# Group C of an eight-core encoder step: masks and bias added by VectorE on the way to SBUF, and the weights turned one item later

## The chip, the cores and the metric

The kernel runs on all 8 cores of one Trainium2 chip, the same program on each core with its own data; no core waits for another. The metric is the device time in microseconds of the slowest core. TensorE (PE in the rows) multiplies, VectorE (DVE), ScalarE (ACT) and GpSimd (POOL) work elementwise, SyncE (SP) issues transfers.

## What is computed

One step of a transformer layer with four kinds of attention (groups A to D, four heads each), for a prompt of 1024 rows and for 8 samples of 16 rows. Group C is differential attention: each head has two score maps, and the second, softmaxed, is subtracted from the first.

```python
s = jnp.einsum('bqhmd,bkhmd->bmhqk', qb.astype(jnp.float32), kf) * scale
s = s + _t5_bias(table, qp, k_pos, SWA_HEADS, T5_HEADS)
mask = (k_pos[None, :] // CHUNK) <= (qp[:, None] // CHUNK)
p = jax.nn.softmax(jnp.where(mask, s, NEG_INF), axis=-1)
w = p[:, 0] - lam * p[:, 1]
return jnp.einsum('bhqk,bkhd->bqhd', w, vf).astype(v.dtype)
```

The outputs are the normed rows, the new keys and values of every group and the log gates.

## The kernel before

Each core owns 128 prompt rows and one sample's 16 rows. It projects keys and values of all 1040 rows, group after group in the order A, C, D, B, and its own queries. The projections take three float32r products per float32 product (`three`, lines 1059 to 1062), from high and low parts of weights and rows.

One list, `schedule()`, sets the order of the work, and every engine walks the same list and does its own part of each step: `V` and `K` are products of values and keys (24 matmuls each), `Q` of queries, `S` score maps, `X` and `X2` the softmax, `T` turning weights through TensorE into a `turned` bank, `O` weights times values, `W` the split of a weight tile, `F` and `FT` sums of the log gates. `merge` lays the attention steps of one group between the projections of the next: a step with tick t comes after the t-th product. `attention_steps` (line 146) is given three tables per group: the ticks of scores, of turns and of outputs, by unit. In group C a unit is one head (0 to 3, both maps) and unit 4 is the sample part. So V, D, 3 below means the third tile of values of group D, and K, D, 0, 1 the second quarter of the first half of its keys.

Two PSUM banks (`projected0` and `projected1`) take all results of V, K, Q, F and O in turn. A product begins only when the result two before it in that list has been read out (`bank_free`, line 1044). ScalarE reads out the values (`values_out`, line 704), VectorE reads out keys, queries, F and O (`keys_out`, `queries_out`, `outputs`). Two further tensors of 1024 columns (`scores0`, `scores1`) hold the score maps, one of each head's maps in each.

For a unit of group C, TensorE (`scores`) makes both maps, line 1206, and then adds onto them, with matmuls against the identity: the slot mask (line 1216), the mask of the other 512 columns (line 1217) and the bias of the last 256 columns (line 1219). VectorE takes the negated maximum of each map (line 921), ScalarE exponentiates each out of PSUM into the tile `work` and sums it (line 745), and VectorE joins the two (lines 949 to 957). Eight transposes (line 1233) turn the result, ScalarE copies it out (line 767), and line 1251 weighs the values. GpSimd prepares `bias_tiles` (line 577), puts the own-block mask of the group into `mask_rows` (line 604), and around the end of group C copies the sample's new keys (line 535), loads what group B needs (lines 513 to 569) and writes the slot row of the gate sums (lines 643 and 646), for which the first scores of group D wait.

## Time and profile before

| | us |
|---|---|
| median of 3 runs | 455.38 (454.58 to 457.71) |
| the profiled execution, its own time | 455.42 |
| its span on the slowest core, core 2 | 453.6 |
| spans of the eight cores | 445.2 to 453.6 |
| outside the span (455.42 - 453.6) | 1.8 |
| busy on core 2, share of the span: TensorE, VectorE, ScalarE, GpSimd | 95%, 35%, 28%, 12% |

The span is the time from the first to the last instruction of a core. All stages named below are read on core 2, in microseconds from the start of its span. Group C's scores run between about 147 and 206; the products among them are those of group D.

### The profile page before, as it was taken

How to read it: one execution, taken by the hardware profiler on the slowest of the kernel's cores; microseconds unless marked ns; L12 is line 12 of the kernel's file. 1: busy time of each engine (PE TensorE's matmuls, PEld its weight loads, DVE VectorE, ACT ScalarE, POOL GpSimd, SP SyncE). 2: the span in 40 equal slices, each digit the busy share in tenths (PEclk: the TensorE clock that was granted, in tenths of full speed). 3: DMA queues.
4: the chain of work that ended last, by engine and by line, in shares of the span. 5: the costliest groups of instructions: out<-in, count | busy, mean ns of one | idle time of the engine just before them, and what ended most of it. 6: DMA issues, size and time to landing. Idle time of an engine off the chain costs nothing. (4 is left out here: it accounts for less than half of the span.)

```text
span 453.6 us, 8223 instructions; the slowest of 8 cores (445.2 to 453.6 us)
## 1 busy us (share of the span) xinstructions
PE 429.6 (95%) x3469; PEld 401.1 (88%) x3469; DVE 156.9 (35%) x324; ACT 125.4 (28%) x272; POOL 52.9 (12%) x70
## 2 busy tenths in 40 slices
PE   8898999999999999999989969999999999999993
PEld 7798999898999888799967858999999999999992
DVE  3567354546453542353333324332111100000024
ACT  4564240737221434122224323322111100000022
POOL 0011654200122000100452000000000000000002
PEclk9898999999999999999989998999999999999998
DMA  7973988410034010003400189567888828788501
GB/s 198 282 260 90 298 271 201 146 48 0 14 126 163 6 46 1 15 1 140 156 14 7 54 226 366 192 200 261 269 261 274 285 94 284 267 263 296 185 1 52
DMA packets 25924, 71.60 MB, mean 158 GB/s; under 512 B 3648, under 2 KB 9896, under 8 KB 25888
## 3 DMA queue, kind: packets, MB, share of 16 engines
q1 hardware_dynamic: 22672, 64.79, 43.8%
q0 software_dynamic: 2976, 6.22, 4.7%
q8 instruction: 28, 0.46, 0.4%
q10 hardware_dynamic: 240, 0.07, 0.1%
q14 instruction: 8, 0.07, 0.0%
HBM read 69.43 MB, written 3.32 MB: 160 GB/s over the span
## 5 line engine op out<-in xcount | busy, mean ns | idle before, releaser
L1060 PE MATMUL projected<-w_values_hi,x_hi 128*128 128x256 f32 (+3 forms) x240 | 70.8, 295 | 5.2 <-DVE x_lo L813 2.7
L1061 PE MATMUL projected<-w_values_lo,x_hi 128*128 128x256 f32 (+3 forms) x240 | 68.8, 287 | 0.0
L1062 PE MATMUL projected<-w_values_hi,x_lo 128*128 128x256 f32 (+3 forms) x240 | 68.6, 286 | 0.0
L1584 PE MATMUL scores<-h_times_gain,weight_ring 128*128 128x144 f32 x512 | 63.3, 286 | 0.5 <-DVE h_times_gain L1543 0.5
L1584 PE MATMUL scores<-hidden,weight_ring 128*128 128x144 f32 x512 | 63.0, 286 | 0.8 <-ACT hidden L1518 0.8
L1584 PEld LDWEIGHTS scores<-hidden,weight_ring 128*128 128x128 f32 x512 | 62.8, 190 | 1.0 <-ACT hidden L1518 1.0
L1584 PEld LDWEIGHTS scores<-h_times_gain,weight_ring 128*128 128x128 f32 x512 | 62.9, 190 | 0.7 <-DVE h_times_gain L1543 0.7
L1060 PE MATMUL projected<-x_hi,w_keys_hi 128*128 128x260 f32 x192 | 55.1, 287 | 0.0
L1062 PE MATMUL projected<-x_hi,w_keys_lo 128*128 128x260 f32 x192 | 54.2, 282 | 0.0
L1061 PE MATMUL projected<-x_lo,w_keys_hi 128*128 128x260 f32 x192 | 54.2, 282 | 0.0
L1060 PEld LDWEIGHTS projected<-w_values_hi,x_hi 128*128 128x128 f32 (+1 forms) x240 | 43.5, 181 | 7.9 <-issue 2.9
L1061 PEld LDWEIGHTS projected<-w_values_lo,x_hi 128*128 128x128 f32 (+1 forms) x240 | 43.8, 182 | 0.8
L1062 PEld LDWEIGHTS projected<-w_values_hi,x_lo 128*128 128x128 f32 (+1 forms) x240 | 43.8, 182 | 0.7
L1060 PEld LDWEIGHTS projected<-x_hi,w_keys_hi 128*128 128x128 f32 x192 | 36.1, 188 | 0.4 <-DVE queries_turned L879 0.2
L1061 PEld LDWEIGHTS projected<-x_lo,w_keys_hi 128*128 128x128 f32 x192 | 36.2, 188 | 0.0
L1062 PEld LDWEIGHTS projected<-x_hi,w_keys_lo 128*128 128x128 f32 x192 | 36.1, 188 | 0.0
L1550 DVE SCALAR_TENSOR_TENSOR hidden_relu<-scores,rms 128x144 f32<-128x144 f32 x32 | 9.7, 307 | 47.7 <-PE scores L1584 47.7
L1498 POOL TENSOR_SCALAR x_own<-h_times_gain,gain_columns 128x144 f32<-128x144 f32 x2 | 1.5, 752 | 192.2 <-DVE h_times_gain L1561 192.2
L1521 ACT ACTIVATE x_own<-scores 128x144 f32<-128x144 f32 x8 | 2.3, 290 | 77.3 <-PE scores L1584 77.3
L1554 DVE TENSOR_TENSOR h_turned<-scores,h_turned 128x144 f32<-128x144 f32 x8 | 2.5, 308 | 61.3 <-PE scores L1584 61.3
L1518 ACT ACTIVATE hidden<-hidden_relu 128x144 f32<-128x144 f32 x32 | 10.1, 322 | 47.4 <-DVE hidden_relu L1550 47.4
L874 DVE TENSOR_TENSOR keys_turned<-projected,x_rstd 128x260 f32<-128x260 f32 (+1 forms) x21 | 9.0, 428 | 31.9 <-PE projected L1062 31.5
(236 smaller groups left out, 604.4 us busy)
## 6 DMA issues: line engine op xcount, KB each, us to landing
weight_ring<-w_up SPq DMA_DIRECT2D x32, 512.0 KB, 4.8
weight_ring<-w_down SPq DMA_DIRECT2D x32, 512.0 KB, 5.5
weight_ring<-w_v SPq DMA_DIRECT2D x8, 512.0 KB, 3.8
work<-x_rows SPq DMA_DIRECT2D x8, 512.0 KB, 10.8
weight_ring<-w_q SPq DMA_DIRECT2D x8, 512.0 KB, 6.8
weight_ring<-w_out SPq DMA_DIRECT2D x8, 512.0 KB, 10.1
weight_ring<-w_ple_gate SPq DMA_DIRECT2D x8, 512.0 KB, 6.0
weight_ring<-w_k SPq DMA_DIRECT2D x6, 512.0 KB, 6.1
```

The source lines that it names most:

```text
L874: nc.vector.tensor_tensor(KT[BUF[g]][:, j, lo:hi], bank(step)[:, 0:hi - lo], rstd[:, lo:hi], ALU.mult).then_inc(read_sem(step), 1)
L1060: nc.tensor.matmul(out, ah, bh, start=first, stop=False)
L1061: nc.tensor.matmul(out, ah, bl, start=False, stop=False)
L1062: return nc.tensor.matmul(out, al, bh, start=False, stop=last)
L1498: nc.gpsimd.tensor_scalar(sg[:, d, :], y[:, d, :], gains[:, G_FIN + d:G_FIN + d + 1], None, ALU.mult).then_inc(y_gain, 1)
L1518: nc.scalar.activation(hid[:, f, :], up[:, f % 4, :], ACT.Square).then_inc(hid_done, 1)
L1521: nc.scalar.activation(sg[:, d, :], product_bank(("gate", d)), ACT.Sigmoid).then_inc(product_read(("gate", d)), 1)
L1550: nc.vector.scalar_tensor_tensor(up[:, f % 4, :], product_bank(("up", f)), 0.0, r[:, 0, :], ALU.max, ALU.mult).then_inc(product_read(("up" ...
L1554: nc.vector.tensor_tensor(h[:, d, :], product_bank(step), h[:, d, :], ALU.add).then_inc(product_read(step), 1)
L1584: last = nc.tensor.matmul(product_bank(step), w[:, (k % KD) * P:(k % KD) * P + P], operand[:, k, :], start=k == 0, stop=k == blocks - 1)
```

## The change

It does four things. Group C's heads 0 to 3 lose the mask and bias matmuls on TensorE: the maps are full when the score products are done. VectorE copies each map out of PSUM into `work` in two instructions, one that adds the key mask to columns 0 to 767 and one that adds the bias to columns 768 to 1023, and takes the maxima from `work`; ScalarE exponentiates in place in `work`. GpSimd adds the mask of the last two blocks to the bias tiles once per kernel, and no longer sets group C's own-block mask; the slot and mask tiles become one tile, `key_masks`. And the ticks of group C's turns go from 3, 6, 9, 12, 15 to 4, 7, 10, 13, 16, those of its outputs from 7, 13, 16 to 9, 15, 17. The sample unit keeps its path.

```diff
-    c = attention_steps("C", {0: 0, 1: 3, 2: 6, 3: 9, 4: 12}, {0: 3, 1: 6, 2: 9, 3: 12, 4: 15}, {0: 7, 2: 13, 4: 16})
+    c = attention_steps("C", {0: 0, 1: 3, 2: 6, 3: 9, 4: 12}, {0: 4, 1: 7, 2: 10, 3: 13, 4: 16}, {0: 9, 2: 15, 4: 17})
...
-            mask = sb("mask_rows", [P, 4 * P], F32R)
+            key_masks = sb("key_masks", [P, SEQ], F32R)
+            slots, mask = key_masks[:, 0:4 * P], key_masks[:, 4 * P:SEQ]
...
                        nc.gpsimd.tensor_tensor(bias[:, :, :], bias[:, :, :], far.unsqueeze(2).broadcast_to((P, 4, 2 * P)), ALU.subtract).then_inc(bias_done[g], 1)
+                        pool.wait_ge(bias_done[g], 1)
+                        pool.wait_ge(mask_in, 64)
+                        for n, part in enumerate((mask[:, 2 * P:3 * P], own_masks[:, 0, :])):
+                            b = bias[:, :, n * P:n * P + P]
+                            nc.gpsimd.tensor_tensor(b, b, part.unsqueeze(1).broadcast_to((P, 4, P)), ALU.add).then_inc(bias_done[g], 1)
...
                         for m, dst in enumerate((probs(g, u), second(g, u))):
                             act.wait_ge(c_max, 2 * u + m + 1)
+                            if u < SAMPLE:
+                                nc.scalar.activation(dst, dst, ACT.Exp, bias=nmax[:, n, m:m + 1], accum_out=sums[:, n, m:m + 1]).then_inc(c_exp, 1)
+                                continue
...
-                    if g == "C":
+                    if g == "C" and u < SAMPLE:
+                        near = SEQ - 2 * P
+                        probs_free(dve, g, u)
+                        if u == 0:
+                            dve.wait_ge(mask_in, 64)
+                            dve.wait_ge(bias_done[g], 3)
+                        for m, dst in enumerate((probs(g, u), second(g, u))):
+                            scores_full(dve, g, u, m)
+                            nc.vector.tensor_tensor(dst[:, 0:near], scores_of(g, u, m)[:, 0:near], key_masks[:, 0:near], ALU.add).then_inc(c_masked, 1)
+                            nc.vector.tensor_tensor(dst[:, near:], scores_of(g, u, m)[:, near:], bias[:, u, :], ALU.add).then_inc(score_read_sem(g, u, m), 1)
+                        for m, dst in enumerate((probs(g, u), second(g, u))):
+                            dve.wait_ge(c_masked, 2 * u + m + 1)
+                            scores_read(dve, g, u, m)
+                            nc.vector.tensor_reduce(nmax[:, n, m:m + 1], dst, AX.X, ALU.max, negate=True).then_inc(c_max, 1)
...
-                            nc.tensor.matmul(scores_of(g, y, m)[:, cols], QT[x][rows, y // 2, 0:P], KT[x][rows, y // 2, cols], start=True, stop=False, skip_group_check=True)
+                            last = nc.tensor.matmul(scores_of(g, y, m)[:, cols], QT[x][rows, y // 2, 0:P], KT[x][rows, y // 2, cols], start=True, stop=g == "C", skip_group_check=True)
+                            if g == "C" and cols.start:
+                                last.then_inc(s_full, 1)
                     if g == "C":
-                        pe.wait_ge(bias_done[g], 1)
+                        return
...
-                        if g == "C":
-                            last = nc.tensor.matmul(out[:, SEQ - 2 * P:SEQ], ident, bias[:, y, :], start=False, stop=True, skip_group_check=True)
```

TensorE at the scores of unit 3 and what follows them, up to the first three matmuls of K, D, 0, 1. Before (L1206 scores, L1233 turns of unit 2, L1134 to L1136 the step F, L1060 to L1062 keys):

```order
L1206 MATMUL scores<-keys_turned,queries_turned 128x512 x4
L1216 MATMUL scores<-slot_mask_rows,identity_rounded 128x512
L1217 MATMUL scores<-mask_rows,identity_rounded 128x512
L1219 MATMUL scores<-bias_tiles,constants_in_sbuf 128x256
L1216 MATMUL scores<-slot_mask_rows,identity_rounded 128x512
L1217 MATMUL scores<-mask_rows,identity_rounded 128x512
L1219 MATMUL scores<-bias_tiles,constants_in_sbuf 128x256
L1233 MATMUL turned<-constants_in_sbuf,work 128x128 x8
L1134 MATMUL projected<-gate_log_sums_before,ones 128x44
L1135 MATMUL projected<-gate_log_masked,constants_in_sbuf 128x40
L1136 MATMUL projected<-gate_log,constants_in_sbuf 128x4
L1060 MATMUL projected<-x_hi,w_keys_hi 128x260
```

and with the change (L1232 scores, L1277 the output of heads 0 and 1, L1160 to L1162 the step F, L1086 keys):

```order
L1232 MATMUL scores<-keys_turned,queries_turned 128x512 x4
L1277 MATMUL projected<-weights_turned,values 64x128 x16
L1160 MATMUL projected<-gate_log_sums_before,ones 128x44
L1161 MATMUL projected<-gate_log_masked,constants_in_sbuf 128x40
L1162 MATMUL projected<-gate_log,constants_in_sbuf 128x4
L1086 MATMUL projected<-x_hi,w_keys_hi 128x260
```

The six adding matmuls are gone, the turn of unit 2 now stands after this product, and the output of heads 0 and 1, which stood two products earlier, now stands between the scores and F: O, F and the product take three banks in a row.

VectorE at the same place, from the read-out of K, D, 0, 0. Before:

```order
L874 TENSOR_TENSOR keys_turned<-projected,x_rstd 128x260 [waits keys_values_stored0,projection_full]
L921 TENSOR_REDUCE row_max_negated<-scores 128x1 [waits scores_full] x2
L1017 COPY fcum_columns<-projected 128x32 [waits projection_full]
L1018 COPY fcum_columns_sample<-projected 128x12
L874 TENSOR_TENSOR keys_turned<-projected,x_rstd 128x260 [waits keys_values_stored0,projection_full]
```

and with the change (L1010 reads out the output of heads 0 and 1):

```order
L883 TENSOR_TENSOR keys_turned<-projected,x_rstd 128x260 [waits keys_values_stored0,projection_full]
L935 TENSOR_TENSOR work<-scores,key_masks 128x768 [waits scores_full,turn_full]
L936 TENSOR_TENSOR work<-scores,bias_tiles 128x256
L935 TENSOR_TENSOR work<-scores,key_masks 128x768 [waits scores_full]
L936 TENSOR_TENSOR work<-scores,bias_tiles 128x256
L940 TENSOR_REDUCE row_max_negated<-work 128x1 [waits scores_read1,diff_masked]
L940 TENSOR_REDUCE row_max_negated<-work 128x1 [waits scores_read0,diff_masked]
L1010 COPY heads_turned<-projected 128x128 [waits projection_full]
L1043 COPY fcum_columns<-projected 128x32 [waits projection_full]
L1044 COPY fcum_columns_sample<-projected 128x12
L883 TENSOR_TENSOR keys_turned<-projected,x_rstd 128x260 [waits keys_values_stored0,projection_full]
```

Four additions stand ahead of the two maxima, and the read-out of the output stands behind all six.

VectorE at the end of group C, up to the gate sums of FT. Before (L986 reads out the sample's output, L861 splits a weight tile, L1023 belongs to FT):

```order
L986 COPY heads_turned<-projected 128x2x16
L861 TENSOR_TENSOR w_values_lo<-weight_ring,w_values_hi 128x4x256
L874 TENSOR_TENSOR keys_turned<-projected,x_rstd 128x260 x2
L1023 SCALAR_TENSOR_TENSOR w_keys_hi<-scores,w_keys_hi 4x512 x2
```

and with the change:

```order
L870 TENSOR_TENSOR w_values_lo<-weight_ring,w_values_hi 128x4x256
L883 TENSOR_TENSOR keys_turned<-projected,x_rstd 128x260
L1012 COPY heads_turned<-projected 128x2x16
L883 TENSOR_TENSOR keys_turned<-projected,x_rstd 128x260
L1049 SCALAR_TENSOR_TENSOR w_keys_hi<-scores,w_keys_hi 4x512 x2
```

Between the sample's output and FT there were two key products; there is one now.

## Rows read from the trace of the kernel before

**Rows 1.** Busy time by stretch: length; PE, PEld, DVE, ACT, POOL; granted clock; DMA
```profile
160.00:170.00 10.00, 10.00 (x70) 8.31 (x70) 4.78 (x6) 4.52 (x10) 0.00 (x0) 1.00 0.10 39
```

**Rows 2.** Timeline of TensorE, scores of unit 0: start us, us, instruction
```profile
147.60 1.99 PE L1206 MATMUL scores<-keys_turned,queries_turned 32*128 32x512 f32 x8
149.51 0.50 PE L1216 MATMUL scores<-slot_mask_rows,identity_rounded 128*128 128x512 f32 x1
...
151.52 0.28 PE L1061 MATMUL projected<-w_values_lo,x_hi 128*128 128x260 f32 x1
```

**Rows 3.** Timeline of VectorE, unit 0 and the first output
```profile
150.71 2.36 DVE L921 TENSOR_REDUCE row_max_negated<-scores 128x1 f32<-128x1024 f32 x2 [5.46 <-PE scores L1219]
...
183.64 0.29 DVE L984 COPY heads_turned<-projected 128x128 f32<-128x128 f32 x1 [0.70 <-PE projected L1251]
```

**Rows 4.** Timeline of ScalarE, unit 0 and the value tile behind it
```profile
152.03 1.12 ACT L745 ACTIVATE work<-scores,row_max_negated 128x1024 f32<-128x1024 f32 x1 [3.70 <-DVE row_max_negated L921]
...
154.13 0.20 ACT L745 ACTIVATION_READ_ACCUMULATOR work<-scores,row_max_negated 128x1 f32 x1
...
154.65 0.47 ACT L716 ACTIVATE values<-projected,x_rstd_columns 128x256 f32<-128x256 f32 x1
```

**Rows 5.** Groups by line and shape, VectorE and ScalarE: count, busy us, mean ns
```profile
L945 DVE TENSOR_TENSOR work<-scores,work 128x1024 f32<-128x1024 f32 x4 | 4.9, 1224 | 0.1
L874 DVE TENSOR_TENSOR keys_turned<-projected,x_rstd 128x260 f32<-128x260 f32 x20 | 8.6, 428 | 30.5 <-PE projected L1062 30.2
L822 DVE TENSOR_REDUCE x_squares_sums<-work 128x1 f32<-128x1024 f32 x4 | 4.9, 1213 | 0.0
L921 DVE TENSOR_REDUCE row_max_negated<-scores 128x1 f32<-128x1024 f32 x8 | 9.4, 1220 | 20.4 <-PE scores L1219 20.4
L955 DVE TENSOR_SCALAR work<-work,second_map_factor 128x1024 f32<-128x1024 f32 x4 | 3.0, 754 | 0.1
L861 DVE TENSOR_TENSOR w_values_lo<-weight_ring,w_values_hi 128x1024 fp32r<-128x1024 f32 x8 | 12.0, 1500 | 3.2 <-ACT w_values_hi L696 3.2
L738 ACT ACTIVATE work<-work 128x1024 f32<-128x1024 f32 x4 | 4.2, 1060 | 0.1
L736 ACT ACTIVATE work<-scores 128x1024 f32<-128x1024 f32 x4 | 4.1, 1015 | 4.2 <-PE scores L1217 4.2
```

**Rows 6.** Timeline of TensorE: later units of group C, turns, first output, F
```profile
160.16 1.99 PE L1206 MATMUL scores<-keys_turned,queries_turned 32*128 32x512 f32 x8
...
163.96 1.04 PE L1233 MATMUL turned<-constants_in_sbuf,work 128*128 128x128 f32 x8
164.75 0.37 PE L1060 MATMUL projected<-w_values_hi,x_hi 128*128 128x260 f32 x1
...
181.63 1.97 PE L1251 MATMUL projected<-weights_turned,values 128*64 128x128 f32 x32 [0.35 <-ACT weights_turned L767]
...
194.03 0.32 PE L1134 MATMUL projected<-gate_log_sums_before,ones 128*128 128x44 f32 x2
...
194.81 0.39 PE L1060 MATMUL projected<-x_hi,w_keys_hi 128*128 128x260 f32 x1
```

**Rows 7.** Timeline: GpSimd's bias of C, its end of C; TensorE's scores of D
```profile
126.43 1.89 POOL L577 TENSOR_TENSOR bias_tiles<-bias_tiles,constants_in_sbuf 128x1024 f32<-128x1024 f32 x1
...
219.35 0.56 POOL L513 DMA_DIRECT2D sample_keys_turned<-cache_k_B  x1 [14.69 <-PE projected L1262]
...
221.37 1.95 POOL L569 DMA_DIRECT2D sample_added_B<-bias_rows_repeated  x4
225.50 0.20 POOL L535 COPY sample_keys_turned<-keys_turned 128x16 f32<-128x16 f32 x1 [2.17 <-DVE keys_turned L874]
...
230.88 2.95 PE L1206 MATMUL scores<-keys_turned,queries_turned 64*128 64x512 f32 x8 [1.88 <-POOL w_keys_lo L646]
```

**Rows 8.** Busy time by stretch, core 2 and then core 4 (columns as in rows 1)
```profile
230.00:240.00 10.00, 9.04 (x45) 6.16 (x46) 4.21 (x7) 2.74 (x5) 3.27 (x3) 0.83 0.01 2
...
230.00:240.00 10.00, 9.92 (x72) 7.67 (x68) 4.56 (x7) 4.30 (x9) 3.51 (x4) 1.00 0.01 2
```

More of the change, by code:

```diff
@@ L378, in encoder @@
             a_abs, a_exp, a_ln, a_sp, a_sum = (sem("stick_" + n) for n in ("abs", "exp", "ln", "softplus", "summed"))
-            c_max, c_rec, c_fac = sem("diff_max"), sem("diff_recip"), sem("diff_factor")
+            c_masked, c_max, c_exp, c_rec, c_fac = sem("diff_masked"), sem("diff_max"), sem("diff_exp"), sem("diff_recip"), sem("diff_factor")
             d_max = sem("forget_max")
@@ L562, in bias_tiles @@
                     else:
-                        pool.wait_ge(s_full, SCORES["C", SAMPLE - 1, 1] + 1)
+                        for m in range(2):
+                            scores_read(pool, "C", SAMPLE - 1, m)
                     at = P - 1
@@ L597, in scale_heads, with change_mask @@
                     nc.gpsimd.tensor_scalar(heads_c, heads_c, dg_column[:, :], None, ALU.mult).then_inc(h_normed, 1)
-                def change_mask(g):
-                    before = GROUPS[GROUPS.index(g) - 1]
-                    pool.wait_ge(s_full, SCORES[before, SAMPLE - 1, maps_of(before) - 1] + 1)
+                def change_mask():
+                    pool.wait_ge(s_full, SCORES["A", SAMPLE - 1, 0] + 1)
                     pool.wait_ge(mask_in, 64)
-                    nc.gpsimd.tensor_copy(mask[:, 3 * P:], own_masks[:, "CD".index(g), :]).then_inc(mask_set, 1)
+                    nc.gpsimd.tensor_copy(mask[:, 3 * P:], own_masks[:, 1, :]).then_inc(mask_set, 1)
                 def attention_inputs():
@@ L652, in pool_steps @@
                         finish_bias("B")
-                    elif kind == "X" and step[2] == SAMPLE and step[1] in "AC":
-                        change_mask("C" if step[1] == "A" else "D")
+                    elif kind == "X" and step[2] == SAMPLE and step[1] == "A":
+                        change_mask()
                     elif kind == "CN":
@@ L741, in attend @@
                     elif g == "C":
-                        probs_free(act, g, u)
+                        if u == SAMPLE:
+                            probs_free(act, g, u)
                         for m, dst in enumerate((probs(g, u), second(g, u))):
                             act.wait_ge(c_max, 2 * u + m + 1)
+                            if u < SAMPLE:
+                                nc.scalar.activation(dst, dst, ACT.Exp, bias=nmax[:, n, m:m + 1], accum_out=sums[:, n, m:m + 1]).then_inc(c_exp, 1)
+                                continue
                             nc.scalar.activation(dst, scores_of(g, u, m), ACT.Exp, bias=nmax[:, n, m:m + 1],
@@ L917, in attend @@
                     n = UNITS[g, u]
-                    if g == "C":
+                    if g == "C" and u < SAMPLE:
[12 more added lines that the diff above has]
+                            nc.vector.tensor_reduce(nmax[:, n, m:m + 1], dst, AX.X, ALU.max, negate=True).then_inc(c_max, 1)
+                    elif g == "C":
                         for m in range(2):
@@ L946, in attend_on @@
                     elif g == "C":
-                        for m in range(2):
-                            scores_read(dve, g, u, m)
+                        if u < SAMPLE:
+                            dve.wait_ge(c_exp, 2 * u + 2)
+                        else:
+                            for m in range(2):
+                                scores_read(dve, g, u, m)
                         nc.vector.reciprocal(rec[:, n, :], sums[:, n, :]).then_inc(c_rec, 1)
@@ L1198, in scores @@
                     pe.wait_ge(rounded, 1)
-                    if g != "A":
-                        pe.wait_ge(mask_set, "CD".index(g) + 1)
+                    if g == "D":
+                        pe.wait_ge(mask_set, 1)
                     halves_of = (slice(0, 4 * P), slice(4 * P, SEQ))
@@ L1216, in scores @@
                             nc.tensor.matmul(out[:, halves_of[0]], ident_r[:, :], slots[:, :], start=False, stop=True, skip_group_check=True)
-                        last = nc.tensor.matmul(out[:, halves_of[1]], ident_r[:, :], mask[:, :], start=False, stop=g != "C", skip_group_check=True)
-                        if g == "C":
-                            last = nc.tensor.matmul(out[:, SEQ - 2 * P:SEQ], ident, bias[:, y, :], start=False, stop=True, skip_group_check=True)
+                        last = nc.tensor.matmul(out[:, halves_of[1]], ident_r[:, :], mask[:, :], start=False, stop=True, skip_group_check=True)
                         last.then_inc(s_full, 1)
```

3 lines of the change are left out of this document (1 added, 2 removed).

## The prediction

> **What bounds the kernel now.** I read the page's busy times first, where TensorE is ahead of every other engine by far (the table of the time before has the shares). Then the busy times by stretch: where group C's scores stand, TensorE is busy all of the time at a granted clock of 1.00, VectorE less than half [rows 1]. So in this stage the end moves by what TensorE's own work takes, plus every gap that appears in it. Then the timelines of the three engines over one unit, which give the length of each step and the room between them, and last the end of group C, where TensorE waits 1.88 us for GpSimd [rows 7].
>
> Lengths on TensorE. Unit 0's scores begin at 147.60 and the adding matmuls at 149.51, so the score products alone hold TensorE for 1.91 us. The next product is under way with its second matmul at 151.52, so it began one step of 0.12 earlier, at 151.40: with the additions the step takes 3.80 us [rows 2]. From 151.40 to unit 1's scores at 160.16 lie three products, 2.92 us each (0.12 a matmul) [rows 2, 6]. A turn takes 0.79 (163.96 to 164.75), the output of two heads 1.97, F 0.78 (194.03 to 194.81) [rows 6].
>
> **What is removed.** Six adding matmuls a unit: 3.80 - 1.91 = 1.89 us, four units, 7.56 us. All of it lies on TensorE's path, as rows 1 shows no gap. The first output waited 0.35 us for a copy of the turned weights [rows 6]; it is now two products later, so this goes too: -0.35.
>
> **What VectorE takes on.** The trace has no addition of 768 or 256 columns out of PSUM. The nearest rows have the same form (PSUM and SBUF in, SBUF out, float32): 1.224 us for 1024 columns, 0.428 for 260 [rows 5]. Between them a column costs (1224 - 428) / 764 = 1.04 ns, which gives 0.957 and 0.424 us. The two maxima of 1.22 us take 2.36 together [rows 3], so back to back each begins 0.08 before the one ahead ends. Four additions: 2 x (0.957 + 0.424) - 4 x 0.08 = 2.44 us. Bounds: as fast as the one-input operation in SBUF (0.754 for 1024), scaled, 2.44 falls to about 1.6; as slow as the splits average (1.500 for 1024, the same operation where it meets other work), it rises to about 3.1 [rows 5]. I take 2.44, because its form is the same and VectorE is alone there (GpSimd is at 0.00 in rows 1). A maximum from SBUF takes 1.213 against 1.220 from PSUM: no gain. An exponential from SBUF costs 0.045 more (1.060 against 1.015) [rows 5].
>
> The Trainium skill ("VectorE: DVE Perf Modes", section on the fixed extra latency of SBUF-source operations) gives VectorE 58 fixed cycles from SBUF and 120 from PSUM, which is 0.065 us less for each maximum that now reads SBUF. By it the sum below would be 0.26 us better, 0.13 at each of the two stalls; the rows show 0.007 less for each, and I go by them.
>
> **One unit's chain, counted from the start of its scores.** Map 0 is full at about 1.6 (1.99 less the last pair of the eight matmuls, about 0.4). Additions to 4.04, first maximum to 5.26, second to 6.40. The first exponential begins 0.10 after its maximum (150.71 + 1.22, then 152.03), at 5.36 [rows 3, 4]; from there to the second read of the accumulator were 2.10 us (154.13 - 152.03), now 2.19: 7.55. Then the read itself and the value tile queued behind it on ScalarE, some 0.7 us: the tile is out at 8.25. Before it was out at 154.65 + 0.47 = 155.12, that is 7.52 [rows 4].
>
> TensorE wants that bank when the second product behind the scores has ended.
> - Unit 0: wanted before at 3.80 + 2 x 2.92 = 9.64, 2.1 us of cover. Now wanted at 1.91 + 5.84 = 7.75, and free at 8.25: a stall of **+0.5 us**.
> - Units 1 and 2: the moved turn now lies between the two products, so the bank is wanted at 7.75 + 0.79 = 8.54. Covered by 0.3 us: 0. The turn's copies now stand behind the value tile on ScalarE, not ahead of it, so they don't lengthen the chain.
> - Unit 3: the new ticks put the output of heads 0 and 1 and F behind these scores, and K, D, 0, 1 needs the bank of that output. It is wanted at 1.91 + 1.97 + 0.78 = 4.66. But VectorE reads it out behind the unit's four additions and two maxima, at 6.32 to 6.61 (0.29, rows 3). A stall of **+2.0 us**. Behind it TensorE's later wishes are late by the same 2 us, so nothing else waits there. Before, the bank wanted here was free long ago.
>
> **GpSimd.** It makes two more additions over 512 columns each, about what its 1024 columns took at 126.43, 1.89 us [rows 7], and one copy less. They end near 130, the first scores of C begin at 147.60: 0, and about 2 us if those 17 us of cover were gone. At the other end the sample's output moves one product closer to the last key product. GpSimd issues group B's loads behind that output, from 219.35 to 221.37 + 1.95 = 223.32, and copies the sample's keys at 225.50 [rows 7]. With one product less between, the keys would be ready for it at 225.50 - 2.92 = 222.58 in the same count, but GpSimd is free at 223.32: 0.74 late. The slot rows and group D's first scores hang on it, and they are already the ones that wait (1.88): **+0.8 us**, a wait of about 2.7. VectorE, with its queue at the end of C only reordered, and ScalarE take nothing from the path there; SP's loads of weights are issued as tiles are used and move along.
>
> **Sum.** -7.56 - 0.35 + 0.5 + 2.0 + 0.8 = -4.6 us against the profiled execution's 455.42 (0.04 above the median of the runs shown): 450.8. One term is left, the clock. After the 1.88 us wait core 2 shows a mean clock of 0.83 over ten microseconds, that is as much as 3.4 us at the lower level (1.2 instead of 2.4 GHz), and 1.7 us lost; core 4, with the same wait, shows 1.00 [rows 8]. These stand for three and five of the eight cores. The stall at unit 3 is a new one of that length: 3/8 x 1.7 = **+0.6**. Forecast **451.4 us**, own range 449.9 to 453.
>
> **The rivals.**
> 1. *The chain is shorter than I count.* With the additions at 1.6 the stall of unit 0 goes and that of unit 3 is 1.2, shorter than any wait after which rows 8 shows a lower clock: -7.56 - 0.35 + 1.2 + 0.8 = -5.9, 449.5 us. For it: the stalls are small differences of long sums. Against: both rows of the same form.
> 2. *The clock takes most of it.* The slowest core loses 1.7 us behind the stall at unit 3 and 1.7 more behind the longer wait ahead of group D: 450.8 + 3.4 = 454.2 us. For it: the slowest of eight is picked, and core 2 fell after such a wait. Against: core 4 did not [rows 8]. The Trainium skill ("TensorE: Matmul & The Clock Gate", Part 1) calls the throttled state the default that activity releases, so any stall is a chance of this loss; the trace agrees on core 2 and not on core 4.
> 3. *The other side: VectorE's additions become the pace of the stage.* If they take x longer than 2.44, each unit stalls: x in units 0 and 3, x - 0.3 in units 1 and 2, 4x - 0.6 in all. The splits' 1.500 gives x = 0.7 and 453.6 us. From x = 1.6 the stalls of units 0 to 2 come near the 1.88 after which the clock fell, two of them at 1.7 each: 5.8 + 3.4 = 9.2, 460.6 us, which is where slower by over 1% begins. The additions would have to take 4 us, 1.65 times what the rows say; nothing on VectorE or GpSimd stands in their way in this stretch [rows 1].
> 4. *The matmuls removed were not on the path.* They would have to run beside the scores; the starts in rows 2 and rows 6 leave no room for that. I give it nothing of its own.
>
> **How the numbers follow.** Forecast 0.61, rival 1 0.15, rival 2 0.17, rival 3 0.07. One per cent, about what a measurement of this kernel can tell from no change, is 4.55 us, and the line is at 450.8, inside the forecast's own range: I count 0.25 of its 0.61 below it and 0.36 above. Rival 1 adds 0.14 to faster and 0.01 to same, rival 2 all of its 0.17 to same. Faster 0.39, same 0.54, slower 0.07. The range reaches to rival 1 less the scatter of the runs at the lower end, 448.3, and beyond rival 2 to 455 at the upper.
>
> **What would show it.** Right: no adding matmul in group C; starts of its scores 1.9 us + 3 products apart plus the stall; 0.957 and 0.424 us on the two additions; a gap of about 0.5 us on TensorE before the third product behind unit 0, ended by ScalarE's value tile; about 2.0 us before K, D, 0, 1, ended by VectorE's copy of the output; 2.7 instead of 1.88 before group D's scores, ended by GpSimd. Wrong: no gap before K, D, 0, 1 (then 2 us faster), gaps in units 1 and 2 (then the chain is longer than I count), or the scores' starts no closer than before.

## The result, and the profile after

| | us |
|---|---|
| kernel before, median of 20 runs | 456.44 |
| changed kernel, median of 20 runs | 453.69 |
| ratio, changed to before | 0.9953, 95% interval 0.9935 to 0.9971 |
| the profiled execution of the changed kernel | 452.74 |

The change makes the kernel 0.5% faster, about 2.1 us, which is within 1%. The forecast was 451.4 against 455.42, a ratio of 0.991, outside the interval. Rival 2, where the clock takes most of the gain, stood at 454.2, a ratio of 0.997. The measurement lies between the two: on the scale of 455.42 it is 453.3, just outside the forecast's own range (449.9 to 453) and inside the outer one (448.3 to 455). The medians in the table take in a few executions in a slower state of the chip, and the ratio, like all ratios below, is of the others alone.

Span and mean clock of each core, changed kernel:

```profile
core 0: 450.9 us, clock 0.978
core 1: 447.4 us, clock 0.984
core 2: 448.8 us, clock 0.978
core 3: 449.2 us, clock 0.981
core 4: 449.7 us, clock 0.985
core 5: 444.0 us, clock 0.992
core 6: 450.4 us, clock 0.984
core 7: 443.0 us, clock 0.991
```

The stages below are read on core 2 again. TensorE around the scores of units 0 and 3 (start us, us, instruction, and in brackets the idle time ahead and what ended it):

```profile
142.75 1.99 PE L1232 MATMUL scores<-keys_turned,queries_turned 32*128 32x512 f32 x8
144.67 0.39 PE L1086 MATMUL projected<-w_values_hi,x_hi 128*128 128x260 f32 x1
144.89 0.28 PE L1087 MATMUL projected<-w_values_lo,x_hi 128*128 128x260 f32 x1
...
150.41 0.28 PE L1088 MATMUL projected<-w_values_hi,x_lo 128*128 128x260 f32 x1
151.45 0.39 PE L1086 MATMUL projected<-w_values_hi,x_hi 128*128 128x260 f32 x1 [0.75 <-ACT values L721]
151.68 0.28 PE L1087 MATMUL projected<-w_values_lo,x_hi 128*128 128x260 f32 x1
...
178.03 1.99 PE L1232 MATMUL scores<-keys_turned,queries_turned 32*128 32x512 f32 x8
179.94 1.97 PE L1277 MATMUL projected<-weights_turned,values 128*64 128x128 f32 x32
...
185.10 0.39 PE L1086 MATMUL projected<-x_hi,w_keys_hi 128*128 128x260 f32 x1 [2.31 <-DVE heads_turned L1010]
...
186.42 0.42 PE L1087 MATMUL projected<-x_lo,w_keys_hi 128*128 128x260 f32 x1
186.64 0.42 PE L1088 MATMUL projected<-x_hi,w_keys_lo 128*128 128x260 f32 x1
```

Against rows 2 and rows 6: the adding matmuls are gone, and two waits are there that weren't, ended by the two instructions that the prediction named. Behind the second one the matmuls of a product, 0.28 us and a step of 0.12 elsewhere, take 0.42 and a step of 0.22.

The matmuls of the scores and of the output stand in these rows as two records each: x8 are the four matmuls of a unit's scores, x32 the sixteen of an output. Those of a product stand as one.

VectorE in the same two units:

```profile
144.87 0.96 DVE L935 TENSOR_TENSOR work<-scores,key_masks 128x768 f32<-128x768 f32 x1 [4.47 <-PE scores L1232]
145.74 0.41 DVE L936 TENSOR_TENSOR work<-scores,bias_tiles 128x256 f32<-128x256 f32 x1
146.07 0.95 DVE L935 TENSOR_TENSOR work<-scores,key_masks 128x768 f32<-128x768 f32 x1
...
147.27 2.33 DVE L940 TENSOR_REDUCE row_max_negated<-work 128x1 f32<-128x1024 f32 x2
...
180.11 0.96 DVE L935 TENSOR_TENSOR work<-scores,key_masks 128x768 f32<-128x768 f32 x1 [0.88 <-PE scores L1232]
...
182.52 2.33 DVE L940 TENSOR_REDUCE row_max_negated<-work 128x1 f32<-128x1024 f32 x2
184.77 0.28 DVE L1010 COPY heads_turned<-projected 128x128 f32<-128x128 f32 x1
```

The first addition begins 2.12 us after the scores (142.75 to 144.87), in unit 3 2.08; the four additions take 2.40 (144.87 to 147.27), and the copy of the output ends 7.02 after the scores' start (185.05 - 178.03).

ScalarE, unit 0, first exponential and the value tile:

```profile
148.51 1.15 ACT L752 ACTIVATE work<-work,row_max_negated 128x1024 f32<-128x1024 f32 x1 [5.03 <-DVE row_max_negated L940]
...
150.94 0.46 ACT L721 ACTIVATE values<-projected,x_rstd_columns 128x256 f32<-128x256 f32 x1
```

Groups by line and shape (count, busy us, mean ns):

```profile
L940 DVE TENSOR_REDUCE row_max_negated<-work 128x1 f32<-128x1024 f32 x8 | 9.3, 1208 | 0.0
...
L752 ACT ACTIVATE work<-work,row_max_negated 128x1024 f32<-128x1024 f32 x8 | 9.1, 1144 | 20.9 <-DVE row_max_negated L940 20.9
...
L681 ACT ACTIVATE work<-work 128x1024 f32<-128x1024 f32 x4 | 4.2, 1058 | 4.4 <-DMA work<-x_rows 4.4
...
L935 DVE TENSOR_TENSOR work<-scores,key_masks 128x768 f32<-128x768 f32 x8 | 7.6, 952 | 10.6 <-PE scores L1232 10.6
...
L936 DVE TENSOR_TENSOR work<-scores,bias_tiles 128x256 f32<-128x256 f32 x8 | 3.3, 414 | 0.0
```

0.952 and 0.414 us for the additions stood as 0.957 and 0.424 in the prediction, interpolated from rows 5.

Busy time by stretch behind the stall of unit 3, core 2 and then core 5, which waited 2.31 us too (length; PE, PEld, DVE, ACT, POOL; granted clock; DMA):

```profile
185.00:190.00 5.00, 4.90 (x28) 4.90 (x29) 0.53 (x4) 1.13 (x2) 0.00 (x0) 0.66 0.02 3
...
185.00:190.00 5.00, 4.39 (x37) 4.39 (x38) 1.88 (x8) 2.42 (x6) 0.00 (x0) 1.00 0.01 3
```

0.66 over five microseconds is 3.4 us at the lower of the two levels, 1.2 instead of 2.4 GHz: core 2 made 28 matmuls in that stretch. From the scores of unit 3 to those of the sample core 5 needs 16.77 us, core 2 18.29. Six of the eight cores look like core 2 (18.04 to 18.30).

GpSimd and TensorE where group D's scores begin:

```profile
218.81 0.23 POOL L535 COPY sample_keys_turned<-keys_turned 128x16 f32<-128x16 f32 x1
218.94 0.77 POOL L541 DMA_DIRECT2D k_D<-keys_turned  x1
...
222.08 1.16 POOL L651 TENSOR_SCALAR w_keys_lo<-key_masks 1x384 fp32r<-1x384 f32 x1
...
223.81 3.68 PE L1232 MATMUL scores<-keys_turned,queries_turned 64*128 64x512 f32 x8 [2.28 <-POOL w_keys_lo L651]
```

GpSimd now goes from its loads to the copy of the sample's keys without the wait of 2.17 us of rows 7: the loads are what makes it late. TensorE's wait is 2.28 us in place of 1.88.

### The profile page after: what moved, and what is told of

The parts are those of the page before. It is cut to its first block and busy times, and to the rows that moved or that the text cites. A ratio compares the mean times of both kernels' runs of the same rounds, so it can differ in the third digit from the quotient of the medians.

```text
span 450.9 us, 8182 instructions; the slowest of 8 cores (443.0 to 450.9 us)
## 1 busy us (share of the span) xinstructions
PE 422.0 (94%) x3437; PEld 394.8 (88%) x3437; DVE 167.9 (37%) x340; ACT 125.5 (28%) x272; POOL 56.1 (12%) x71
## 5 line engine op out<-in xcount | busy, mean ns | idle before, releaser
L1086 PE MATMUL projected<-w_values_hi,x_hi 128*128 128x256 f32 (+3 forms) x240 | 70.5, 294 | 6.5 <-DVE x_lo L822 3.8
L1086 PE MATMUL projected<-x_hi,w_keys_hi 128*128 128x260 f32 x192 | 56.2, 293 | 2.4 <-DVE heads_turned L1010 2.3
L1086 PEld LDWEIGHTS projected<-w_values_hi,x_hi 128*128 128x128 f32 (+1 forms) x240 | 42.8, 178 | 11.6 <-issue 5.7
L1086 PEld LDWEIGHTS projected<-x_hi,w_keys_hi 128*128 128x128 f32 x192 | 36.8, 192 | 3.3 <-DVE heads_turned L1010 2.4
```

What stands on the lines that cost most here:

```text
L1086: nc.tensor.matmul(out, ah, bh, start=first, stop=False)
```

## The experiments

Each is read by the same four distances on TensorE, taken from one profiled execution on all eight cores, besides its time. All are in microseconds; C is the first scores of group C, 3 those of its unit 3, s the sample's, FT the gate sums, D the first scores of group D. Where cores differ, it is by the clock, and the first figure is that of cores on which it held. "Fell" counts the cores that show a lower clock behind unit 3 (in e4, behind the wait ahead of the first output), and the last column those behind the wait for D.

| kernel | ratio to before (95%) | scores of C, steps | 3 to s | C to FT | FT to D | fell | at D |
|---|---|---|---|---|---|---|---|
| before | | 12.56, 13.41, 15.78 | 14.27 | 77.20 | 6.10 | 0 | 3 |
| the change | 0.9953 (0.9935 to 0.9971) | 11.78, 11.75, 11.75 | 16.77 or 18.04 to 18.31 | 73.07 or 74.4 to 74.6 | 6.48 | 6 | 2 |
| e1 copy first | 0.9887 (0.9867 to 0.9907) | 11.78, 11.76, 11.75 | 14.51 | 70.83 | 6.48 | 0 | 3 |
| e2 fill, 16 | 0.9960 (0.9947 to 0.9973) | 11.78, 11.76, 11.75 | 17.98 | 74.30 | 6.49 | 0 | 5 |
| e3 value first | 0.9947 (0.9927 to 0.9968) | 10.76, 11.62, 11.61 | 16.77 or 18.10 to 19.48 | 71.78 or 73.1 to 74.5 | 6.48 | 6 | 2 |
| e4 old ticks | 1.0023 (0.9995 to 1.0050) | 11.78, 12.72, 17.25 or 18.8 to 20.0 | 13.37 | 76.30 or 77.8 to 79.0 | 6.08 | 7 | 3 |
| e5 fill, 8 | 0.9913 (0.9891 to 0.9935) | 11.78, 11.75, 11.75 | 16.77 | 73.07 | 6.48 | 0 | 2 |
| e6 ticks alone | 0.9998 (0.9975 to 1.0022) | 12.56, 13.44, 13.41 | 16.38 | 76.82 | 6.38 | 0 | 8 |
| e7 sample back | 0.9959 (0.9940 to 0.9979) | 11.77, 11.75, 11.75 | 16.77 or 18.22 to 18.32 | 73.07 or 74.6 | 6.08 | 5 | 3 |
| e8 all three | 0.9846 (0.9819 to 0.9874) | 10.76, 11.62, 11.61 | 14.52 | 69.54 | 6.08 | 0 | 2 |
| e9 slots late | 0.9863 (0.9839 to 0.9888) | 11.78, 11.75, 11.74 | 16.77 or 18.05 to 18.32 | 73.07 or 74.3 to 74.6 | 4.19 | 6 | 0 |
| e10 all four | 0.9761 (0.9732 to 0.9791) | 10.76, 11.62, 11.61 | 14.52 | 69.54 | 4.19 | 0 | 0 |

**e1, the read-out of the output ahead of the maxima.** In unit 3 VectorE copies the output of heads 0 and 1 between its additions and its maxima.

```diff
+                        if u == SAMPLE - 1:
+                            outputs(g, 0)
                         for m, dst in enumerate((probs(g, u), second(g, u))):
                             dve.wait_ge(c_masked, 2 * u + m + 1)
...
-                    elif kind == "O":
+                    elif kind == "O" and step != ("O", "C", 0):
```

> The changed kernel, but VectorE reads out the output of heads 0 and 1 between the four additions and the two maxima of unit 3, not behind them. My theory (the loss is the stall of 2.3 us ahead of K, D, 0, 1 and the lower clock that follows it on most cores): the gap shrinks to about 0.2 us, the granted clock stays 1.00 behind it on all cores, from unit 0's scores to FT 71.0 us on every core (changed kernel 73.1 where the clock held, 74.3 to 74.6 where it fell), ratio to the kernel before 0.987. Rival (the clock falls there or later in any case, stall or not): only the 2.1 us of the gap come back, ratio 0.991. Rival (the missing gain is lost behind the attention stage): the distance shrinks, the ratio stays 0.995.

```profile
184.43 0.42 DVE L936 TENSOR_TENSOR work<-scores,bias_tiles 128x256 f32<-128x256 f32 x1
184.76 0.28 DVE L1012 COPY heads_turned<-projected 128x128 f32<-128x128 f32 x1
184.96 2.34 DVE L942 TENSOR_REDUCE row_max_negated<-work 128x1 f32<-128x1024 f32 x2
```

On core 2 the scores of this unit begin at 180.28 and the product K, D, 0, 1 at 185.10, with no idle time ahead of it that the timeline shows. The stage is 2.24 us shorter than in the change where the clock held (73.07 - 70.83), 3.5 to 3.8 shorter than where it fell, and no core fell. The ratio is 0.0066 better, 3.0 us. That is more than the stall alone, 0.0049, though the intervals don't part the two; the distances do. So the stall is VectorE's queue order, as the prediction had it, and on six of eight cores it costs more than its length.

**e2 and e5, the gap filled.** TensorE multiplies ones into a bank that is free, sixteen times in e2 and eight times in e5, between F and K, D, 0, 1. That is work added; nothing reads it.

```diff
                     elif kind == "F":
                         gate_sums(step)
+                        n = TURNS["T", "C", 1, 4]
+                        turn_read(pe, n)
+                        keep_clock(8, TB[n % 2][:, 0:P])
```

> The changed kernel with sixteen 128x128 matmuls of ones written to a free turned bank between F and K, D, 0, 1, where TensorE waits; nothing of the computation changes and the wait itself stays. My theory: the clock stays at 1.00 behind the wait on all cores, the distance from unit 0's scores to FT is 73.1 us on all of them, and the ratio to the kernel before is 0.992. Rival (the clock falls for another reason, or not because TensorE idles): as the changed kernel, 0.995, with six of eight cores at 74.3 to 74.6. If the sixteen take longer than the gap, the distance is longer by what they exceed it.

> The changed kernel with eight matmuls of ones instead of the sixteen of the fill run, behind F and ahead of K, D, 0, 1. Sixteen took 3.5 us (the distance from unit 3's scores to the sample's scores was 17.98 against 16.77, with a gap of 2.31 filled), so eight take about 1.75 and end inside the gap. Theory (the gap of 2.31 us lets the clock fall and that costs 1.5 us on the cores where it falls): distance 16.77 us on all eight cores, granted clock 1.00 behind it everywhere, a gap of about 0.55 us left, first scores of group C to FT 73.07 on all; ratio to the kernel before about 0.992 to 0.993, 0.3% better than the change. Rival (the clock falls for another reason than the gap): the fall is still there on some cores, distance 18.0 to 18.3 there, ratio 0.995.

Sixteen overran the gap by 1.21 us (17.98 - 16.77): the clock held on all eight cores, but what it gave back went into the surplus work, and the ratio is that of the change. So e2 shows the clock and not its price. Eight (sixteen records) end inside the gap (core 2):

```profile
186.16 2.05 PE L1146 MATMUL turned<-ones 128*128 128x128 f32 x16
188.54 0.39 PE L1086 MATMUL projected<-x_hi,w_keys_hi 128*128 128x260 f32 x1 [0.33 <-DVE heads_turned L1010]
```

```profile
185.00:190.00 5.00, 4.67 (x42) 4.24 (x37) 3.66 (x7) 2.38 (x4) 0.00 (x0) 1.00 0.01 3
190.00:195.00 5.00, 5.00 (x45) 5.00 (x44) 2.76 (x5) 1.08 (x2) 0.00 (x0) 1.00 0.00 0
```

The distance is 16.77 on all cores and the ratio 0.0040 better than the change's, 1.8 us, though TensorE does the same work at the same moment and eight matmuls more. That is the price of the clock on the slowest core: the intervals of the two just touch at 0.9935, so its size is loose, but its sign and place are in the distances of all cores.

**e3, the value tile ahead of the exponentials.** In units 0 to 2 ScalarE takes the step V in front of X. The rows are of core 0.

```diff
+                steps = list(steps)
+                for u, t in ((0, 1), (1, 4), (2, 7)):
+                    if ("X", "C", u) in steps:
+                        n = steps.index(("X", "C", u))
+                        assert steps[n + 1] == ("V", "D", t)
+                        steps[n], steps[n + 1] = steps[n + 1], steps[n]
```

> The changed kernel, but ScalarE reads out the value tile behind the scores of units 0, 1 and 2 ahead of the unit's exponentials, for which it waits anyway. My theory (the value tile queued behind the longer chain stalls TensorE): the gap of 0.75 us of unit 0 and those of about 0.3 us of units 1 and 2 go, the starts of the scores stand 10.7 us apart behind unit 0 and 11.5 behind units 1 and 2 (changed kernel: 11.75 each), 1.6 us less in all, ratio 0.992; the gap at unit 3 stays at 2.3. Rival (those units are paced by something else, such as the score maps' own release): 11.75 stays, ratio 0.995.

```profile
148.00 0.47 ACT L727 ACTIVATE values<-projected,x_rstd_columns 128x256 f32<-128x256 f32 x1
148.50 1.15 ACT L758 ACTIVATE work<-work,row_max_negated 128x1024 f32<-128x1024 f32 x1
```

The value tile is read while VectorE takes the maxima and delays the exponential by nothing (148.50 there, 148.51 above, with the scores at 142.74 and 142.75). The steps are as expected, 1.29 us less. The first of them shrinks by 1.02, though the wait that it had was shown as 0.75. Units 1 and 2, which had no wait that the profile shows, give 0.13 each. The time did not follow. Six cores fell behind the stall of unit 3, but six did in the change too, and only one fell deeper here (by 2.7 us), so the falls there don't account for it. The gain would be 0.0028, and the intervals of the two, each 0.002 to either side, can't exclude it. In e8, where the stall is gone, the same step is taken again.

**e4, the old ticks.** The masks and the bias are on VectorE as in the change, all ticks are as before.

```diff
-{0: 4, 1: 7, 2: 10, 3: 13, 4: 16}, {0: 9, 2: 15, 4: 17})
+{0: 3, 1: 6, 2: 9, 3: 12, 4: 15}, {0: 7, 2: 13, 4: 16})
```

> The changed kernel with the old ticks of group C's turns and outputs. My theory (ScalarE's copies of the turned weights stand behind the longer chain and ahead of the value tile): stalls of 0.75 us in unit 0, 1.2 in unit 1, about 3.4 ahead of the first output in unit 2 and 0.5 in unit 3, none of 2.3 at K, D, 0, 1, and 1.88 as before ahead of group D; -7.56 - 0.35 + 0.75 + 1.2 + 3.4 + 0.5 = -2.1, and 1.7 lost to the clock behind the stall of 3.4: ratio 0.999. Rival (the ticks only moved the stalls and are worth nothing): as the changed kernel, 0.995.

Core 4, on which the clock held:

```profile
178.78 1.97 PE L1277 MATMUL projected<-weights_turned,values 128*64 128x128 f32 x32 [3.60 <-ACT weights_turned L776]
...
193.94 0.39 PE L1086 MATMUL projected<-x_hi,w_keys_hi 128*128 128x260 f32 x1 [0.67 <-DVE fcum_columns_sample L1044]
```

The longer chain needs the later turns: with the old ones TensorE waits 3.60 us for the copies of the turned weights, and all that the matmuls gave is gone. It was dearer than I had expected (ratio 0.999): even on core 4 the way from C to D is only 0.9 us shorter than before (82.4 for 83.3), where 2.1 were expected, and a wait of 0.67 stands at K, D, 0, 1, where I had none.

**e6, the new ticks alone.** The kernel before with the new ticks, masks and bias on TensorE; the rows are of core 2.

> The kernel before with the new ticks alone; masks and bias stay on TensorE. Theory (the stall at unit 3 comes from VectorE's read-out of the output behind four additions and two maxima): the maps are full at 3.8 us, the maxima end at 6.2, the output is wanted to be read at 5.8 and F ends at 6.6, so the stall before K, D, 0, 1 is at most 0.2 us; units 0 to 2 have no stall; the 0.35 us in front of the first output goes; the wait ahead of group D's scores is 2.3 instead of 1.9. First scores of C to FT 77.20 - 0.35 + 0 to 0.2, so 76.8 to 77.1; ratio 0.999 to 1.001. Rival (the ticks alone make the stall): a gap of 2 us or more there and ratio 1.004 or above.

```profile
189.00 2.36 DVE L921 TENSOR_REDUCE row_max_negated<-scores 128x1 f32<-128x1024 f32 x2 [2.58 <-PE scores L1219]
191.81 0.29 DVE L984 COPY heads_turned<-projected 128x128 f32<-128x128 f32 x1 [0.45 <-PE projected L1251]
```

Here VectorE waits for the output, 0.45 us, where in the change the output waits for VectorE. No stall at K, D, 0, 1, and the stage up to FT is 0.38 us shorter than before. Of that the wait for D takes 0.28 back. The ticks are worth nothing alone; they cost nothing either, and e4 shows that VectorE's additions need them. Behind the wait for D, 2.19 us here, all eight cores fell.

**e7, the sample's turn and output at their old ticks**, 15 and 16.

> The changed kernel with the sample's turn and output at their old ticks (15 and 16). Theory (the sample's output one product closer to the end of group C leaves GpSimd 0.4 us late): the wait ahead of group D's scores is back at 1.9 from 2.3, FT to D's scores 6.1 from 6.5, everything ahead of it as in the change (stall of 2.31 at unit 3 too); ratio about 0.4 us, 0.1%, under the change's 0.9953. Rival (GpSimd is late for its own added work or for the DMA, wherever the sample stands): 2.3 stays.

FT to D is back at 6.08 and the wait at 1.88 to 1.91, on all cores. Of 0.4 us nothing can be seen in the ratio (0.9959 against 0.9953), and five cores fell behind the stall, as before.

**e8, all three mends.**

> Three mends together: VectorE's copy of the first output ahead of unit 3's maxima, ScalarE's value tile ahead of the exponentials in units 0 to 2, the sample's turn and output at their old ticks. If the three costs are separate and each is on TensorE's path: score distances 10.8, 11.6, 11.6; unit 3 to the sample 14.5; first scores of C to FT about 69.5 on all cores (70.83 - 1.29), and 6.1 from FT to D's scores (1.9 of wait); against the kernel before 77.20 + 6.10 = 83.3 now 75.6, 7.7 us less, ratio 0.983 to 0.985. Rival (part of it is given back, as the value tile's 1.29 us were in time): about 0.987, no better than the copy alone at 0.9887.

C to D is 75.62 us, expected 75.6, and the three add up. Against e1 the value tile and the sample give 1.29 + 0.40 = 1.69 us, 0.0037; the ratio moved by 0.0041, though the intervals overlap. So here the value tile's gain is in the time, as far as the intervals can tell.

**e9, the wait for the slot rows behind the score products.** Only the picker matmuls (L1243) read the rows that GpSimd writes; the products of keys and queries ahead of them don't. This is the change with that wait moved, on core 2.

```diff
                         evacuated(pe, ("FT",))
-                        pe.wait_ge(f_slots, 3)
...
+                    if g == "D":
+                        pe.wait_ge(f_slots, 3)
                     for _, y, m in lanes:
```

> The changed kernel with TensorE's wait for GpSimd's slot rows moved behind the eight score products of unit 0 of group D, ahead of the picker matmuls that read those rows. It tests the second place of the clock term: the wait ahead of group D's scores, 2.30 us, after which the clock fell on cores 2 and 4 of the change and on three cores of the kernel before. Theory (the clock falls behind gaps of about 2 us and not behind short ones): the products (1.9 us) run inside the wait, a gap of about 0.4 us stays behind them, no core shows a clock under 1.00 there, and 1.9 us go on every core; at unit 3 all is as in the change, with the fall on some cores. Ratio 0.9953 - 0.0042 = 0.991, or 0.989 where the slowest core also gets back the 1.5 us. Rival (the clock there falls for what comes after, the group D work): the fall stays on some cores, ratio 0.991 or above.

```profile
224.65 1.16 POOL L651 TENSOR_SCALAR w_keys_lo<-key_masks 1x384 fp32r<-1x384 f32 x1
```

```profile
224.10 1.99 PE L1231 MATMUL scores<-keys_turned,queries_turned 64*128 64x512 f32 x8
226.02 0.72 PE L1243 MATMUL scores<-w_keys_hi,head_picker 65*128 65x512 f32 x2
```

The score products run while GpSimd writes. The whole wait is gone, 2.29 us (6.48 to 4.19), and no gap of 0.4 is left, which I had expected: the picker matmuls begin 0.21 after GpSimd's end (225.81), where in the change the score products began 0.57 after it (223.24 to 223.81). What the 0.36 between the two is, was not tried. No core shows a lower clock there, and the stretch behind D's scores still is 218.6 us on the fastest cores, so nothing is given back. The ratio, 0.9863, is better than the 0.989 to 0.991 that I expected, and 0.0090 better than the change's, 4.1 us. 2.29 of it is the wait. The rest is of the size of a fall of the clock, and none is left at this place, but the intervals leave room for less; besides, only three cores fell at the third place told of below, six in the change, and that isn't this experiment's doing as far as anything shows.

**e10, all four together.**

> The three mends and the moved wait for the slot rows together. Both long gaps of TensorE around group C are gone. Expected: first scores of C to FT 69.55 on all cores, FT to group D's scores 4.2 (6.08 less 1.88), no lower clock in the stage on any core, and the stretch behind group D's first scores the shortest seen, 218.5 us less what moved, on all cores. Ratio: 0.9846 less 1.9 us (0.0042) and less up to 1.5 us of clock on the slowest core (0.003): 0.977 to 0.981. Rival (the slowest core is set by its late start or by the clock elsewhere, late in the kernel): 0.981 or above.

Core 0, the stage in two halves:

```profile
145.00:185.00 40.00, 39.94 (x313) 33.56 (x312) 27.18 (x46) 16.01 (x38) 2.15 (x4) 1.00 0.07 22
185.00:225.00 40.00, 40.00 (x361) 36.97 (x361) 17.90 (x34) 12.27 (x24) 11.24 (x15) 1.00 0.28 88
```

TensorE is busy for 79.94 of 80 us at the full clock. C to D is 73.73 us against 83.3 before, 9.6 less, and the ratio is 0.9761 (0.9732 to 0.9791), 2.4% or 10.9 us; just under the 0.977 to 0.981 that was expected. This version beats both kernels.

## Why the prediction was wrong

It named every wait that the profile shows, where it came and what ended it, and it had the ratio wrong by 0.4%, more than the measurement's uncertainty. What failed is the clock term, +0.6 us where 1.5 came on six of eight cores, and the sizes of the stalls, which came from one misread step: when the maps are full. The rest of the mechanism was right. Each term now has a measurement of its own, by the distances of the table, where the clock held:

| term | forecast | measured | from |
|---|---|---|---|
| adding matmuls | -7.56 | -7.28 | e6 to e8, C to FT |
| output's wait, by the ticks | -0.35 | -0.38 | before to e6 |
| stall of unit 0; units 1 and 2 | +0.5; 0 | +1.02; +0.26 | change to e3 |
| stall of unit 3 | +2.0 | +2.24 | change to e1 |
| wait ahead of D | +0.8 | +0.38 | before to the change |
| sum without the clock | -4.6 | -3.75 | C to D, 83.3 to 79.55 |
| clock | +0.6 | +1.5 on six of eight cores | change, core 5 against core 2 |
| sum | -4.0 | -2.2 | C to D, 83.3 to 81.1 |

-2.2 of 455.4 us is 0.48%, the measured 0.5%; that it fits so closely is in part luck, as the scatter told at the end shows. By the prediction's own steps:

**What bounds the kernel.** Right: each microsecond taken from or added to TensorE's row in this stage is in the distance. e10 removed 9.6 us of stage and the time fell by 10.9.

**What is removed.** Nearly right. A step of the scores shrank by 1.80 us (e6 to e8, 12.56 to 10.76) and not by 1.89. I had put the start of the next product at 151.40, one step ahead of the row at 151.52. The row ahead of it, of the kernel before, shows it at 151.21:

```profile
151.21 0.47 PE L1060 MATMUL projected<-w_values_hi,x_hi 128*128 128x260 f32 x1
```

Its first step is 0.31 and not 0.12, and after the change 0.22: the first matmul behind another kind of work costs a little either way, and what is saved is read between matmuls inside a product.

**VectorE's additions.** Right: 2.40 us for 2.44, and each duration within 0.01. The Trainium skill ("VectorE: DVE Perf Modes", section on the fixed extra latency) would have each maximum 0.065 us shorter out of SBUF; the rows have 1208 ns against 1220 [rows 5], so by this measurement the maxima gained 0.01 each, and the 0.26 us that the rule gives weren't there.

**One unit's chain.** The first step of it failed. I had map 0 full at 1.6, as if its matmuls ended 0.4 ahead of the last pair's; VectorE began at 2.12, behind all eight records. The single records show why: they start in pairs, one of each map, at 142.752 and 142.759, 143.286 and 143.292, 143.715 and 143.721, 144.144 and 144.151. The two maps are made side by side, and both are done with the last pair, at 144.73. The kernel before has the same pairs, so this could have been read from it. Whether map 0 would be full earlier with the matmuls in another order was not tried. The rest of the chain added up (4.52 from scores to the first maximum, 2.40 of it additions), less 0.1 because the exponential and the read-out overlap more than I counted: the value tile was out at 8.65 (151.40 - 142.75), forecast 8.25. TensorE's next matmul would have stood at 150.53, 7.78 after the scores, forecast 7.75.

**The stalls' prices.** Here is the second thing that was missed. The wait of unit 0 is shown as 0.75. But between the starts of the matmuls on its two sides lie 1.04 us in place of 0.12, which is 0.92, and the first step behind it is 0.23 in place of 0.12: 1.03, and e3 got back 1.02. The last matmul's own 0.28 us count as busy, of which 0.16 would lie under the next ones. And units 1 and 2 lost 0.13 each with no wait shown. 8.65 is 0.11 past the 8.54 at which I had put the want for the bank there, so the 0.3 of cover was eaten up.

**Unit 3.** Place and releaser right, and the price 2.24 for 2.0, by the same late start (the copy ended at 7.02, forecast 6.61). Here nothing comes on top of the wait shown, 2.31: ahead of it stand F's small matmuls and not a product.

**GpSimd.** Right in what makes it late (its loads), and too dear: 0.38 for 0.8. I counted the keys' copy as coming 0.74 behind its time and all else behind it unmoved. With its wait gone, the pause of 0.36 us between this copy and the store of k_D, which GpSimd still makes in e8 behind a copy that waited, went too: 218.81 + 0.23 to 218.94 shows none.

**The clock.** The term that failed most. I took from rows 8 that three cores of eight fall behind a wait of 1.88 us and lose 1.7 each, and set 3/8 of that. Behind the stall of unit 3 six of eight fell, and over the four kernels that have it (the change, e3, e7, e9) 23 of 32; the waits ahead of D, 1.88 to 2.32 us, brought a fall on 33 of 80 (all rows of the table but e9 and e10). And the metric is the slowest core, which a mean over the cores understates: a loss on six of eight cores counts almost in full. Rival 2 had this mechanism at 3.4 us, with one fall at each place on the slowest core; one fall of 1.5 is what came in the stage. The Trainium skill ("TensorE: Matmul & The Clock Gate", Part 1) calls the throttled state the default, which activity releases. The traces agree with that: eight matmuls in the gap held the clock on all cores.

**The rivals.** Rival 1 (no stall in unit 0) is refuted by the row at 151.45. Rival 3 (additions as the pace) too, its x is below zero. Rival 4 is refuted by e6 against e8: without the adding matmuls the stage is 7.28 us shorter. Rival 2 was right in kind and about half of it in size. The lower bound for the additions, 1.6, on which rival 1 stands, comes out as 1.4 if it is worked out as the upper one was (2.762 x 0.754 / 1.224 - 0.32); measured were 2.40, so nothing hangs on it.

What stays open: why this wait lets the clock fall on more cores than that ahead of D, where the lengths are alike. In both the engine had been busy for a long time; here small matmuls, F and the output, ran just ahead of it, there a product. And ahead of D the count itself goes from two cores of eight (e3, e5, 2.3 us) to all eight (e6, 2.19 us).

There is also a third place, in all kernels alike, some 40 us behind D's first scores, where TensorE waits for ScalarE ahead of scores of group B. In the kernel before, core 3 and then core 5:

```profile
265.14 0.70 PE L1193 MATMUL scores<-keys_turned,queries_turned 64*128 64x256 f32 x4 [1.25 <-ACT work L756]
...
271.14 1.22 PE L1193 MATMUL scores<-keys_turned,queries_turned 64*128 64x256 f32 x4 [2.59 <-ACT work L756]
```

The wait is 1.25 us on some cores and 1.8 to 5.3 on the others. Over the twelve kernels no core fell there behind 1.25 (24 of 96), and 58 of the other 72 did: four of eight in the kernel before, six in the change, three in e9, all eight in e1. So the stretch behind D's first scores takes from 218.5 to 226.7 us by core, and a ratio can differ by 0.3% from what this stage gives. Why the wait there differs from core to core was not tried.

## What to carry to other kernels

When a step moves from the engine that sets the end to one with room, look at what else stands in the receiving engine's queue behind it: a short read-out for which the first engine waits belongs ahead of the long work, and here two such moves of order, the sample's turn and output put back by one item, and one wait put where its data is read, were worth four times the change itself. Where a stall on TensorE nears 2 us, count a fall of the clock besides its length, and count it on the slowest core, not on the mean of the cores. If a gap can't be removed, work that nobody reads, shorter than the gap, can buy the clock back: it did here, for about 0.4%. And ask of every wait that is only just covered what 0.5 us of error in the chain would do to it.

## What the runs showed of the hardware

- Two maps whose matmuls lie on separate row groups, issued in turn, are made side by side: their records start in pairs 0.01 us apart, and VectorE could start on the first map only 2.12 us after the first of them, when both were done.
- A wait shown as 0.75 us between two products cost 1.02. One of 2.31 behind small matmuls cost 2.24, with a wait of 0.06 left in its place.
- Behind a wait of 2.31 us the clock fell to its lower level on 23 of 32 cores, behind one of 3.60 on 7 of 8, behind 1.88 to 2.32 ahead of D on 33 of 80, behind waits of 0.33, 0.67, 0.75, 0.86 and 1.25 on none. A fall cost 1.3 to 1.6 us; on two cores, which show 6.8 us at the lower level in place of 3.4, it cost 2.7.
- An exponential in place from SBUF took 1.144 us behind a maximum, where one of group A, in place too, takes 1.060 [rows 5], 0.08 less. SBUF explains 0.03 of it: the same exponentials took 1.112 out of PSUM in the kernel before (L745). The sum that it also writes isn't it: an activation in place that is followed by a read of its accumulator (L681, 128 rows) takes 1.058. What it is was not tried; the exponentials of group C take the negated maxima as their bias, where these two take none.
